# Both maxima first at the first pair, and the last two output sums one by one between the last turns

## The chip, the cores and the metric

The kernel runs on the 8 cores of one Trainium2 chip, in one launch. Each core has its own engines: TensorE (matrix products, PE in the profile; its weight loads are PEld), VectorE (DVE), ScalarE (ACT), GpSimd (POOL) and SyncE (SP), which issues the transfers. The metric is the device time of the slowest core in microseconds (us). The cores don't exchange anything.

## The reference

One step of a hybrid encoder layer (depth 1) for 1024 prompt frames and for 64 new frames of a running stream with 1024 cached ones. Attention and a short convolution read the same normalised input, and both go through one output projection:

```python
h = rmsnorm(x, norm_g)
proj = h @ w_in
q, k, v, g_a, f_pre, cb, cc, ch, g_c = jnp.split(proj, SPLIT_POINTS, axis=-1)
...
c = jnp.cumsum(logf, axis=1)
s = q.k * ATTN_SCALE + c_q - c_k ;  p = softmax(s, causal) ;  att = p @ v
...
z = cb * conv3(cc * ch)
mix = jnp.concatenate([rmsnorm(att, att_g) * jax.nn.silu(g_a),
                       rmsnorm(z, conv_g) * jax.nn.silu(g_c)], axis=-1)
out = x + mix @ w_out
```

There are 8 heads of 64, and the model's width is 1024. All is in float32; where accuracy wants it, a product is taken in three parts from a high and a low half.

## The kernel before

Each core owns 128 prompt frames and 16 slots for new frames (some 140 columns, `YC`, in all), but needs keys and values of all frames. So it first projects keys, values and forget logits for eight tiles of 128 frames, with the products for its own frames ("own blocks", `own(b)`, 24 of them, each a 128-column slice of `w_in`) and the attention of the new frames put in between. The last section, from about 161 us, is what the change touches:

- `scores(j)` makes the logits of a pair of heads, 2j and 2j+1, each 128 x 1024 in two banks of PSUM: banks 0 and 1 for the even head, 3 and 4 for the odd one.
- VectorE takes the row maximum (`top`), ScalarE the exponential with its sum (`soft`, into `prob`), VectorE divides by the sum (`scale_p`). TensorE transposes the result in two halves of four blocks (`turn_p(i)`, "turn" i, into banks 5 and 6), VectorE copies bank 5 (`p_first`), ScalarE bank 6 (`p_second`), and TensorE multiplies with the values (`weigh(j)`, once for a pair, into bank 7). `put_att` of VectorE takes that out and applies the gate.
- The output projection has 8 column blocks. Its convolution branch ("output sums on z") is spread over the loop of pairs: `out_z(j)` makes blocks 2j and 2j+1 in bank 2 (`Z_BANK`), and `put_z(j)` adds both to `y_out` in one instruction of 280 columns. Its attention branch, `out_a(n)`, comes behind the last `weigh` in the banks that `A_BANKS` lists. For three blocks the first three quarters are done early, and then the square sum for the attention's norm. VectorE then scales each sum (`y_sum`), and GpSimd adds it to `y_out`, except for the last block.
- Behind `scores(0)` TensorE makes the last two own blocks, 22 in bank 5 (`SIDE`) and 23 in bank 7, while VectorE and ScalarE work on the first pair. VectorE copies them out with `take_block`. Turn 0 writes bank 5, so it waits for the copy of block 22 and for the first division.

Every engine works its list in the order in which the code is written; semaphores couple the lists. Nothing is scheduled automatically. TensorE's order for the pairs is: `scores(j)`, turn 2j-1, `out_z(j-1)`, `weigh(j-1)`, turn 2j; behind the loop turn 7, `out_z(3)`, `weigh(3)`. SyncE's queue has all its loads issued by 161 us, then four small stores, and the output's stores at the end.

Of the kernel before, what the change touches and what calls it, by code (L numbers as in the profile page):

```python
# [14 lines left out]
ALU = mybir.AluOpType  # L15
# [10 lines left out]
NH = 8  # L26
# [3 lines left out]
CJ = CD // P  # L30
# [12 lines left out]
YC = OC - HALO  # L43
# [7 lines left out]
NOWN = 24  # L51
KINDS = [("q", j) for j in range(CJ)] + [(k, j) for j in range(CJ) for k in "ChB"] + [("g", j) for j in range(CJ)] + [
    ("a", j) for j in range(CJ)]
NOUT = DM // P
# [27 lines left out]
def build(nc, x_tiles, x_rows, x_own, w_kvf, w_blocks, w_outs, small, squares, masks,  # L82
          cached_lf, y_t, k_own, v_own, lf_own, k_new, v_new, lf_new, last_u):
    ctx = ExitStack()
    with ctx:
# [65 lines left out]
        z = put("z", [P, CJ, YC], F32)  # L151
# [68 lines left out]
        y_out = put("y_out", [P, NOUT, YC], F32)  # L220
# [10 lines left out]
        ps = ctx.enter_context(nc.psum_tensor("ps", [P, 8, 512], F32))  # L231
# [75 lines left out]
        exp_made = sem("exp_made")  # L307
# [31 lines left out]
        out_z_made = sem("out_z_made")  # L339
# [49 lines left out]


        Z_BANK = 2
        A_BANKS = [3, 4, 0, 1, 5, Z_BANK, 3, 4]

        def x_view(p):
            return xh[:, p % 2, :].rearrange("p (k s n) -> p k s n", s=2, n=P)
# [370 lines left out]
        @program.gpsimd  # L766
        def _(pool):
            pool.memset(ones_f[:, :], 1.0).then_inc(pads_made, 1)

            pool.memset(qs[:, :, :], 0.0).then_inc(pads_made, 1)  # L770
            pool.memset(lf[:, NEW, :], 0.0).then_inc(pads_made, 1)

            pool.memset(head_ones[:, :], 0.0).then_inc(pads_made, 1)
            pool.memset(run[:, :, :, :], 0.0).then_inc(pads_made, 1)
            pool.memset(run_s[:, :, :, :], 0.0).then_inc(pads_made, 1)
            pool.wait_ge(pads_made, 6)
            pool.memset(head_ones[0:HD, 0:HD], 1.0).then_inc(pads_made, 1)
            pool.memset(head_ones[HD:P, HD:P], 1.0).then_inc(pads_made, 1)
            pool.wait_ge(pads_made, 8)
            pool.memset(neg_ct_s[:, :].bitcast(F32), 0.0).then_inc(sample_c_cleared, 1)  # L780

            pool.wait_ge(own_squared, 1)
            for n, half in enumerate((CJ, 2, 1)):
                if n:
                    pool.wait_ge(own_folded, n)
                pool.tensor_tensor(own_sq[:, 0:half, :], own_sq[:, 0:half, :], own_sq[:, half:2 * half, :], ALU.add).then_inc(own_folded, 1)

            def fold(squares, folded, ready):

                for j in range(1, CJ):  # L790
                    pool.wait_ge(ready, j + 1)
                    if j > 1:
                        pool.wait_ge(folded, j - 1)
                    pool.tensor_tensor(squares[:, 0, :], squares[:, 0, :], squares[:, j, :], ALU.add).then_inc(folded, 1)

            pool.wait_ge(x_squared, NT)
            pool.memset(neg_c2[:, :, :, :], 0.0).then_inc(c_cleared, 1)
            fold(z_sq, z_folded, z_squared)

            pool.wait_ge(chunk_made, 3 * NT)  # L800
            pool.tensor_copy(sel[:, :, :], pick.unsqueeze(2).to_broadcast([P, CJ, P])).then_inc(sel_made, 1)
            pool.wait_ge(k_taken, 2 * NT)
            pool.tensor_tensor(k_out[:, :].rearrange("p (h d) -> p h d", d=HD), kn[:, LAST % 2, :].rearrange("p (h d) -> p h d", d=HD),
                               gk_row[:, :].unsqueeze(1).to_broadcast([P, NH, HD]), ALU.mult).then_inc(k_gained, 1)
            pool.memset(att_t[:, :, P:S0], 0.0).then_inc(gaps_zeroed, 1)
            pool.wait_ge(sample_put, 1)
            pool.tensor_copy(att_t[:, :, S0:YC], att_s[:, :, :]).then_inc(sample_joined, 1)
            fold(a_sq, a_folded, a_squared)
            for n in range(NOUT - 1):

                pool.wait_ge(out_z_put, n // 2 + 1)
                pool.wait_ge(y_normed, n + 1)
                pool.tensor_tensor(y_out[:, n, :], y_out[:, n, :], y_sum[:, n % 3, :], ALU.add).then_inc(y_made, 1)

        @program.vector
        def _(dve):
# [62 lines left out]
            def take_block(b):  # L879

                kind, j = KINDS[b]
                cols = own_cols(kind)
                got = ps[:, own_bank(b), 0:cols.stop - cols.start]
                dve.wait_ge(block_made, b + 1)
                if kind in "qag":
                    to = {"q": q_f, "a": ga, "g": gc}[kind]
                    dve.tensor_copy(to[:, j, :], got).then_inc(block_taken, 1)
                if kind == "C":
                    dve.tensor_copy(c_sb[:, :], got).then_inc(block_taken, 1)
                    dve.wait_ge(block_taken, b + 1)  # L890
                if kind == "h":
                    dve.tensor_tensor(u_sb[:, :], got, c_sb[:, :], ALU.mult).then_inc(block_taken, 1)
                    dve.wait_ge(block_taken, b + 1)

                    s = slice(HALO + P, HALO + P + HALO)
                    link(dve.tensor_tensor(u_sb[:, s], u_sb[:, s], past[:, j, :], ALU.add))
                    dve.tensor_copy(u_last[:, j, 0:2], u_sb[:, P:P + HALO]).then_inc(u_kept, 1)
                    dve.tensor_copy(u_last[:, j, 2:4], u_sb[:, OC - HALO:OC]).then_inc(u_kept, 1)
                    link(dve.tensor_scalar(y_cv[:, :], u_sb[:, 0:YC], tap[:, j, 0:1], None, ALU.mult))
                    for n in (1, 2):  # L900
                        link(dve.scalar_tensor_tensor(out=y_cv[:, :], in0=u_sb[:, n:n + YC], scalar=tap[:, j, n:n + 1],
                                                      in1=y_cv[:, :], op0=ALU.mult, op1=ALU.add))
                if kind == "B":
                    dve.tensor_tensor(z[:, j, :], got, y_cv[:, :], ALU.mult).then_inc(block_taken, 1)
                    dve.wait_ge(block_taken, b + 1)
# [210 lines left out]
            def scale_p(i):  # L1116

                dve.wait_ge(exp_made, i + 1)
                link(dve.reciprocal(rden[:, i:i + 1], den[:, i:i + 1]))
                dve.tensor_scalar(prob[:, i % 2, :], prob[:, i % 2, :], rden[:, i:i + 1], None, ALU.mult).then_inc(p_scaled, 1)  # L1120

            def p_first(i):

                dve.wait_ge(p_turned, 2 * i + 1)
                if i >= 4:

                    dve.wait_ge(weighed, i // 2 - 1)
                dve.tensor_copy(pt[:, i // 2 % 2, 0:CJ, i % 2, :], ps[:, 5, :].rearrange("p (b n) -> p b n", n=P)).then_inc(p_taken_dve, 1)

            def put_att(j):  # L1130

                dve.wait_ge(weighed, j + 1)
                if j == 0:
                    dve.wait_ge(gaps_zeroed, 1)
                    dve.wait_ge(sample_joined, 1)
                dve.tensor_copy(att_t[:, j, 0:P], ps[:, 7, j * P:(j + 1) * P]).then_inc(att_put, 1)
                dve.wait_ge(att_put, j + 1)
                if j == 0:
                    dve.wait_ge(gates_made, 2)
                dve.scalar_tensor_tensor(out=att_g[:, j, :], in0=att_t[:, j, :], scalar=ga_g[:, j:j + 1], in1=ga[:, j, :],  # L1140
                                         op0=ALU.mult, op1=ALU.mult).then_inc(att_gated, 1)
# [9 lines left out]

            for n in range(CJ):
                top(2 * n)
                if n == 0:
                    take_block(NOWN - 2)
                else:
                    p_first(2 * n - 1)
                top(2 * n + 1)
                if n == 0:
                    take_block(NOWN - 1)  # L1160
                scale_p(2 * n)
                if n:
                    put_z(n - 1)
                scale_p(2 * n + 1)
                p_first(2 * n)
                if n:
                    put_att(n - 1)
            p_first(NH - 1)
            put_z(CJ - 1)
            put_att(CJ - 1)  # L1170
            dve.wait_ge(a_rooted, 1)
            link(dve.reciprocal(a_inv[:, :], a_inv[:, :]))
# [18 lines left out]
        def _(pe):  # L1191
# [301 lines left out]
            def out_a_bank(n):  # L1493

                bank = A_BANKS[n]
                if bank in A_BANKS[0:n]:
                    pe.wait_ge(y_normed, A_BANKS.index(bank) + 1)
                elif bank == Z_BANK:
                    pe.wait_ge(out_z_put, CJ)
                elif bank == SIDE:  # L1500
                    pe.wait_ge(p_taken_dve, NH)
                else:
                    pe.wait_ge(exp_made, NH)
# [5 lines left out]
            for j in range(1, CJ):  # L1509
                scores(j)  # L1510
                turn_p(2 * j - 1)
                out_z(j - 1)
                weigh(j - 1)
                turn_p(2 * j)
            turn_p(NH - 1)
            out_z(CJ - 1)
            weigh(CJ - 1)

            def out_a(n, k0, k1):
# [122 lines left out]
```

## Time and profile before

| | us |
|---|---|
| median of 3 runs | 212.97 (212.87 to 213.26) |
| the profiled execution | 211.99 |
| its span on the slowest core, core 6 | 210.2 |
| spans of the 8 cores | 208.0 to 210.2 |
| TensorE busy | 199.1 |
| VectorE busy | 107.7 |
| ScalarE busy | 92.6 |
| GpSimd busy | 14.0 |

The span is from the first to the last instruction of the core; the time of an execution also has what lies around it. In the rows, PE L1454 are the turns, L1465 `weigh`, L1479 the output sums, L1234 own blocks, DVE L1113 the maxima, L1119 and L1120 the division, L887 the copy of a block, L1128 the copy of bank 5, L1149 `put_z`, ACT L729 the exponential, L738 the copy of bank 6. A TensorE row's duration has its pipeline's latency in it, so that rows overlap; the chain of waits counts from end to end.

### The profile page before, as it was taken

Reading aid. Unit: us, or ns where it says so; the run is one execution under the profiler, and the core shown is the slowest. Engines: PE = TensorE matmul, PEld = TensorE weight load, DVE = VectorE, ACT = ScalarE, POOL = GpSimd, SP = SyncE. Lnnn points to the kernel's source line nnn. Section 1 sums busy time; section 2 is a strip of 40 time slices with the busy share of each in tenths; the row PEclk is TensorE's granted clock in tenths of the full one; section 3 lists DMA queues with packets and bytes.
Section 4 is the critical chain, followed back from the end, with each engine's and each line's share of the span. In section 5 each row is a group of like instructions: output and inputs, shape, how many; then the busy total and the mean of one; then the engine's idle time right before and its main releaser. Section 6 shows DMA issues by size and latency. Waiting matters only on the chain.

```text
span 210.2 us, 3884 instructions; the slowest of 8 cores (208.0 to 210.2 us)
## 1 busy us (share of the span) xinstructions
PE 199.1 (95%) x1569; PEld 190.0 (90%) x1569; DVE 107.7 (51%) x259; ACT 92.6 (44%) x171; POOL 14.0 (7%) x34
## 2 busy tenths in 40 slices
PE   8199999899999999999999999999999889999994
PEld 7199999899999999999979999999998778888993
DVE  0286582833636643398432245105466669769342
ACT  2374563653671642422141817306375467526400
POOL 4003100000000000000000001100012000000033
PEclk9669999999999999999999999999999999999999
DMA  6989895599755345163409973069358990000003
GB/s 118 280 245 302 253 263 228 163 309 366 271 193 161 87 140 218 56 203 122 177 9 300 289 296 111 0 200 363 106 143 226 285 374 23 3 0 0 3 0 109
DMA packets 12673, 36.76 MB, mean 175 GB/s; under 512 B 1776, under 2 KB 3952, under 8 KB 12656
## 3 DMA queue, kind: packets, MB, share of 16 engines
q1 hardware_dynamic: 12656, 36.53, 54.8%
q8 instruction: 12, 0.20, 0.4%
q14 instruction: 5, 0.04, 0.1%
HBM read 35.15 MB, written 1.37 MB: 174 GB/s over the span
## 4 chain that ended last, share of the span: by engine, by line
PE 78%; DMA 13%; DVE 3%; ACT 3%; SPq 1%; issue 1%; POOLq 0%; ACTq 0%
PE ps L1234 20%; PE ps L1193 11%; PE ps L1195 11%; PE ps L1194 11%; DMA xt<-in_x_rows 8%; PE ps L1479 7%; DMA w_raw<-in_w_kvf 5%; PE ps L1465 4%; PE ps L1454 4%; PE ps L1224 2%; PE ps L1434 1%; ACT xt L550 1%; PE ps L1343 1%; PE ps L1436 1%; PE ps L1311 1%; PE ps L1438 1%
## 5 line engine op out<-in xcount | busy, mean ns | idle before, releaser
L1193 PE MATMUL ps<-w_hi,xh 128*128 128x320 f32 (+1 forms) x192 | 64.3, 335 | 5.4 <-DVE xh L834 4.6
L1194 PE MATMUL ps<-w_lo,xh 128*128 128x320 f32 (+1 forms) x192 | 62.0, 323 | 0.0
L1195 PE MATMUL ps<-w_hi,xh 128*128 128x320 f32 (+1 forms) x192 | 62.0, 323 | 0.0
L1193 PEld LDWEIGHTS ps<-w_hi,xh 128*128 128x128 f32 x192 | 36.7, 191 | 7.0 <-issue 4.9
L1194 PEld LDWEIGHTS ps<-w_lo,xh 128*128 128x128 f32 x192 | 36.8, 192 | 0.0
L1195 PEld LDWEIGHTS ps<-w_hi,xh 128*128 128x128 f32 x192 | 36.7, 191 | 0.0
L1234 PE MATMUL ps<-ho,w_raw 128*128 128x140 f32 (+1 forms) x224 | 29.1, 283 | 0.0
L1234 PEld LDWEIGHTS ps<-ho,w_raw 128*128 128x128 f32 x224 | 28.1, 189 | 0.2 <-issue 0.2
L1234 PE MATMUL ps<-ho,ring 128*128 128x140 f32 (+1 forms) x160 | 20.5, 283 | 0.0
L1234 PEld LDWEIGHTS ps<-ho,ring 128*128 128x128 f32 x160 | 20.0, 189 | 0.0
L839 DVE SCALAR_TENSOR_TENSOR w_lo<-w_raw,small_f,w_hi 128x1032 fp32r<-128x1032 f32 (+2 forms) x9 | 10.6, 1174 | 13.2 <-ACT w_hi L543 13.2
L543 ACT ACTIVATE w_hi<-w_raw,small_f 128x1032 fp32r<-128x1032 f32 (+2 forms) x9 | 9.5, 1060 | 12.6 <-DMA w_raw<-in_w_kvf 12.6
L589 ACT ACTIVATE v_sb<-ps,x_inv 128x384 f32<-128x384 f32 x8 | 4.6, 579 | 23.7 <-PE ps L1195 23.7
L829 DVE TENSOR_TENSOR xh<-xr,xh 128x1024 fp32r<-128x1024 f32 (+1 forms) x8 | 9.3, 1157 | 8.7 <-ACT xh L535 8.6
L729 ACT ACTIVATE prob<-ps,neg_max 128x1024 f32<-128x1024 f32 x8 | 8.9, 1113 | 9.9 <-DVE neg_max L1113 9.8
L1113 DVE TENSOR_REDUCE neg_max<-ps 128x1 f32<-128x1024 f32 x8 | 9.8, 1219 | 5.3 <-PE ps L1442 5.3
L550 ACT ACTIVATE xt<-xt 128x1024 f32<-128x1024 f32 x8 | 8.4, 1051 | 5.4 <-DMA xt<-in_x_rows 5.4
L851 DVE TENSOR_REDUCE k_ss<-k_sq 128x8 f32<-128x512 f32 x8 | 5.5, 682 | 9.6 <-ACT k_sq L571 9.6
L1454 PE MATMUL ps<-squares_f,prob 128*128 128x128 f32 x64 | 8.6, 277 | 1.7 <-DVE prob L1120 1.3
L571 ACT ACTIVATE k_sq<-ps 128x192 f32<-128x192 f32 x8 | 2.6, 331 | 16.6 <-PE ps L1195 16.6
L535 ACT CAST xh<-xr 128x1024 fp32r<-128x1024 f32 (+1 forms) x8 | 7.9, 986 | 3.1 <-DMA xr<-in_x_tiles 3.1
L1454 PEld LDWEIGHTS ps<-squares_f,prob 128*128 128x128 f32 x64 | 6.9, 141 | 2.6 <-DVE prob L1120 1.5
(211 smaller groups left out, 259.8 us busy)
## 6 DMA issues: line engine op xcount, KB each, us to landing
w_raw<-in_w_blocks SPq DMA_DIRECT2D x18, 512.0 KB, 7.5
ring<-in_w_blocks SPq DMA_DIRECT2D x14, 512.0 KB, 6.7
w_raw<-in_w_kvf SPq DMA_DIRECT2D x8, 516.0 KB, 7.7
xt<-in_x_rows SPq DMA_DIRECT2D x8, 512.0 KB, 6.6
outs<-in_w_outs SPq DMA_DIRECT2D x8, 512.0 KB, 11.0
xr<-in_x_tiles SPq DMA_DIRECT2D x6, 512.0 KB, 6.3
xr<-in_x_tiles SPq DMA_DIRECT2D x2, 384.0 KB, 8.7
xo<-in_x_own SPq DMA_DIRECT2D x1, 568.0 KB, 6.5
```

Source lines behind the costliest of these rows:

```text
L543: act.activation(w_hi[:, k, c0:c1], w_raw[:, k % RAW, c0:c1], ACT.Copy, scale=gx[:, k:k + 1]).then_inc(w_high_made if c1 == KVF else w_fir ...
L550: act.activation(xt[:, :], xt[:, :], ACT.Square, accum_out=x_ss[:, t:t + 1]).then_inc(x_squared, 1)
L729: act.activation(prob[:, i % 2, :], ps[:, s:s + 2, :].rearrange("p b n -> p (b n)"), ACT.Exp, bias=neg_max[:, i:i + 1], accum_out=den[:, i ...
L829: dve.tensor_tensor(v[:, ks, 1, :], x_raw(p)[:, ks, :], v[:, ks, 0, :].bitcast(F32), ALU.subtract).then_inc(x_low_made, 1)
L839: dve.scalar_tensor_tensor(out=w_lo[:, k, c0:c1], in0=w_raw[:, k % RAW, c0:c1], scalar=gx[:, k:k + 1], in1=w_hi[:, k, c0:c1].bitcast(F32), ...
L1113: dve.tensor_reduce(neg_max[:, i:i + 1], ps[:, s:s + 2, :].rearrange("p b n -> p (b n)"), AX, ALU.max, negate=True).then_inc(max_made, 1)
L1193: pe.matmul(out, a_hi, b_hi_, start=first, stop=False)
L1194: pe.matmul(out, a_hi, b_lo_, start=False, stop=False)
L1195: return pe.matmul(out, a_lo, b_hi_, start=False, stop=last)
L1234: m = pe.matmul(out, w[:, k, :], ho[:, k, cols], start=k == 0, stop=k == KD - 1)
L1454: m = pe.transpose(ps[:, 5 + g, n * P:(n + 1) * P], prob[:, i % 2, b * P:(b + 1) * P], ident)
L1479: m = pe.matmul(out, w[:, n % 2, k, :], src[:, k, :], start=k == 0, stop=k == CJ - 1)
```

## The change

At the first pair, VectorE takes the second maximum right behind the first, then copies block 22, divides the first head's exponentials, and only then copies block 23 and divides the second's. For the other pairs its order is as it was.

`out_z(3)` is taken apart. Its first block (6) is made behind turn 6 in bank 2; its second (7) behind turn 7, in bank 0, which the even heads' logits have left. VectorE adds them in two instructions of 140 columns, one ahead of its copy for turn 7 and one behind it. The attention branch's blocks 2 and 3 change banks (0 and 1 become 1 and 0), and block 3 waits for the add out of bank 0. GpSimd's condition has a new term that is zero for all blocks of its loop.

```diff
         Z_BANK = 2
-        A_BANKS = [3, 4, 0, 1, 5, Z_BANK, 3, 4]
+        SIDE_Z = 0
+        A_BANKS = [3, 4, 1, SIDE_Z, 5, Z_BANK, 3, 4]
...
-                pool.wait_ge(out_z_put, n // 2 + 1)
+                pool.wait_ge(out_z_put, n // 2 + 1 + (n == NOUT - 1))
...
             for n in range(CJ):
                 top(2 * n)
-                if n == 0:
-                    take_block(NOWN - 2)
-                else:
+                if n:
                     p_first(2 * n - 1)
                 top(2 * n + 1)
                 if n == 0:
+                    take_block(NOWN - 2)
+                scale_p(2 * n)
+                if n == 0:
                     take_block(NOWN - 1)
-                scale_p(2 * n)
-                if n:
+                else:
                     put_z(n - 1)
                 scale_p(2 * n + 1)
                 p_first(2 * n)
                 if n:
                     put_att(n - 1)
+            dve.wait_ge(out_z_made, CJ)
+            dve.tensor_tensor(y_out[:, NOUT - 2, :], ps[:, Z_BANK, 0:YC], y_out[:, NOUT - 2, :], ALU.add).then_inc(out_z_put, 1)
             p_first(NH - 1)
-            put_z(CJ - 1)
+            dve.wait_ge(out_z_made, CJ + 1)
+            dve.tensor_tensor(y_out[:, NOUT - 1, :], ps[:, SIDE_Z, 0:YC], y_out[:, NOUT - 1, :], ALU.add).then_inc(out_z_put, 1)
             put_att(CJ - 1)
...
+                elif bank == SIDE_Z:
+                    pe.wait_ge(out_z_put, CJ + 1)
...
+            pe.wait_ge(out_z_put, CJ - 1)
+            project("z", NOUT - 2, ps[:, Z_BANK, 0:YC], 0, CJ).then_inc(out_z_made, 1)
             turn_p(NH - 1)
-            out_z(CJ - 1)
+            pe.wait_ge(exp_made, NH - 1)
+            project("z", NOUT - 1, ps[:, SIDE_Z, 0:YC], 0, CJ).then_inc(out_z_made, 1)
             weigh(CJ - 1)
```

VectorE's list at the first pair, before (`neg_max` is a maximum, `ga` a block's copy, `rden` and `prob` a division, `pt` the copy of bank 5):

```order
L1113 TENSOR_REDUCE neg_max<-ps 128x1
L887 COPY ga<-ps 128x140
L1113 TENSOR_REDUCE neg_max<-ps 128x1
L887 COPY ga<-ps 128x140
L1119 RECIPROCAL rden<-den 128x1
L1120 TENSOR_SCALAR prob<-prob,rden 128x1024
L1119 RECIPROCAL rden<-den 128x1
L1120 TENSOR_SCALAR prob<-prob,rden 128x1024
L1128 COPY pt<-ps 128x4x128
```

And the same place now (the lines are numbered one higher):

```order
L1114 TENSOR_REDUCE neg_max<-ps 128x1 x2
L888 COPY ga<-ps 128x140
L1120 RECIPROCAL rden<-den 128x1
L1121 TENSOR_SCALAR prob<-prob,rden 128x1024
L888 COPY ga<-ps 128x140
L1120 RECIPROCAL rden<-den 128x1
L1121 TENSOR_SCALAR prob<-prob,rden 128x1024
L1129 COPY pt<-ps 128x4x128
```

The first copy went behind the second maximum, and the first division ahead of the second copy.

TensorE's list at the last pair, before, from the last logits' mask on (`squares_f,prob` are turns, `z,outs` output sums on z, `pt,v_sb` a weighted sum, `att_g,outs` the attention branch):

```order
L1442 MATMUL ps<-future_b,ident_b 128x128 x2
L1454 MATMUL ps<-squares_f,prob 128x128 x8
L1479 MATMUL ps<-z,outs 128x140 x8
L1465 MATMUL ps<-pt,v_sb 64x128 x16
L1454 MATMUL ps<-squares_f,prob 128x128 x16
L1479 MATMUL ps<-z,outs 128x140 x8
L1465 MATMUL ps<-pt,v_sb 64x128 x16
L1479 MATMUL ps<-att_g,outs 128x140 x9
```

And now:

```order
L1446 MATMUL ps<-future_b,ident_b 128x128 x2
L1458 MATMUL ps<-squares_f,prob 128x128 x8
L1483 MATMUL ps<-z,outs 128x140 x8
L1469 MATMUL ps<-pt,v_sb 64x128 x16
L1458 MATMUL ps<-squares_f,prob 128x128 x8
L1483 MATMUL ps<-z,outs 128x140 x4
L1458 MATMUL ps<-squares_f,prob 128x128 x8
L1483 MATMUL ps<-z,outs 128x140 x4
L1469 MATMUL ps<-pt,v_sb 64x128 x16
```

The 16 turns in a row are cut in two with one output sum between them, and the other sum stands behind. (A float32 matmul here is two in the profile's counts, so that 4 are x8 there.)

## Rows read from the trace of the kernel before

**Rows 1.** The page's head and its first part: busy time of each engine.
```profile
span 210.2 us, 3884 instructions; the slowest of 8 cores (208.0 to 210.2 us)
PE 199.1 (95%) x1569; PEld 190.0 (90%) x1569; DVE 107.7 (51%) x259; ACT 92.6 (44%) x171; POOL 14.0 (7%) x34
```

**Rows 2.** Chain of waits in order of time, 163 to 199 us: start, us, what.
```profile
163.72 3.88 PE ps L1234 x32
...
168.04 0.77 DVE prob L1120
...
168.85 1.09 PE ps L1454 x8
...
172.20 0.88 PE ps L1454 x8
...
176.89 1.02 PE ps L1454 x8
...
192.82 0.60 PE ps L1454 x4
...
193.44 0.70 DVE pt L1128
...
194.28 1.06 PE ps L1454 x8
195.34 1.91 PE ps L1479 x16
197.25 1.90 PE ps L1465 x32
```

**Rows 3.** Timeline of VectorE: start, us, line, operation, out<-in [idle before <-releaser].
```profile
163.70 1.23 DVE L1113 TENSOR_REDUCE neg_max<-ps 128x1 f32<-128x1024 f32 x1 [0.80 <-PE ps L1442]
165.72 0.30 DVE L887 COPY ga<-ps 128x140 f32<-128x140 f32 x1 [0.80 <-PE ps L1234]
165.94 1.21 DVE L1113 TENSOR_REDUCE neg_max<-ps 128x1 f32<-128x1024 f32 x1
...
172.18 1.22 DVE L1113 TENSOR_REDUCE neg_max<-ps 128x1 f32<-128x1024 f32 x1 [1.93 <-PE ps L1442]
173.32 0.68 DVE L1128 COPY pt<-ps 128x512 f32<-128x512 f32 x1
173.92 1.21 DVE L1113 TENSOR_REDUCE neg_max<-ps 128x1 f32<-128x1024 f32 x1
...
205.34 0.30 DVE L1180 TENSOR_TENSOR y_sum<-ps,a_inv 128x140 f32<-128x140 f32 x1 [0.34 <-PE ps L1479]
```

**Rows 4.** Timeline of ScalarE over the first two pairs, with the same columns.
```profile
164.96 1.11 ACT L729 ACTIVATE prob<-ps,neg_max 128x1024 f32<-128x1024 f32 x1 [3.66 <-DVE neg_max L1113]
165.97 0.19 ACT L729 ACTIVATION_READ_ACCUMULATOR prob<-ps,neg_max 128x1 f32 x1
...
170.58 1.28 ACT L753 ACT_TABLE_LOAD   x1
...
172.56 1.28 ACT L754 ACT_TABLE_LOAD   x1
...
173.97 1.10 ACT L729 ACTIVATE prob<-ps,neg_max 128x1024 f32<-128x1024 f32 x1
...
175.06 0.58 ACT L738 COPY pt<-ps 128x512 f32<-128x512 f32 x1
```

**Rows 5.** Timeline of TensorE's weight loads at turn 0, with the same columns.
```profile
168.84 0.86 PEld L1454 LDWEIGHTS ps<-squares_f,prob 128*128 128x128 f32 x8 [1.46 <-DVE prob L1120]
```

**Rows 6.** Timeline around the sample branch's turns behind an own block.
```profile
126.17 2.07 PE L1234 MATMUL ps<-ho,w_raw 128*128 128x140 f32 x16
...
127.96 0.92 PEld L1329 LDWEIGHTS ps<-squares_f,p_s 128*128 128x128 f32 x8
128.08 1.04 PE L1329 MATMUL ps<-squares_f,p_s 128*128 128x128 f32 x8
```

**Rows 7.** One stretch: length, busy us (count) of PE, PEld, DVE, ACT, POOL; PEclk, DMA share, GB/s.
```profile
172.00:173.00 1.00, 1.00 (x11) 1.00 (x12) 0.82 (x1) 0.98 (x2) 0.00 (x0) 1.00 0.97 344
```

## The prediction

> **What bounds the kernel now.** I read the head of the page first, then the chain of waits over the last 60 us, then each engine's timeline there. The span is 210.2 us and TensorE is busy for 95% of it [rows 1], so only time in which TensorE stands still can be won without taking work away. The chain [rows 2] shows where it stands still behind the projection: in two places. After the two block products that follow the first scores, the chain leaves TensorE at 167.60, passes through VectorE (block copy, reciprocal, division of the first exponentials) and returns at 168.85. At the last turns it leaves TensorE at 193.42 (192.82 + 0.60), passes through VectorE's copy of bank 5, and returns at 194.28. Everywhere else from 163.72 on it is TensorE behind TensorE, up to the last sums. These two places are where the diff works.
>
> **First place, before.** VectorE takes the first maximum at 163.70, waits for block 22, copies it (165.72), and only then takes the second maximum (165.94) [rows 3]. Both score tiles were ready at 163.7, so that maximum was held back by the copy ahead of it in the queue. The copy of block 23 waits for TensorE until 167.60, and the first division is queued behind it although its exponential was done at 166.16 (165.97 + 0.19) [rows 4]. The first turn needs that division.
>
> **First place, after, step by step.** The second maximum follows the first at the pace that the rows show, 1.14 us from start to start (172.18 to 173.32) [rows 3]: 163.70 + 1.14 = 164.84. The copy of block 22, whose product ends about 165.66 (163.72 + half of 3.88 [rows 2]), starts at 164.84 + 1.14 = 165.98. It holds the queue for 0.22 us (165.72 to 165.94 [rows 3]), so the reciprocal starts when its exponential is in, 166.20. The division starts 0.19 us later and takes 0.77 [rows 2]: it ends at about 167.16. TensorE finishes block 23 at 167.60, so 0.44 us of cover is left, and TensorE should not wait at all. One cost is hidden here: the first exponential (164.96 to 166.07) now runs beside the second maximum. The second pair already does this, with the exponential at 173.97 beside the maximum at 173.92, and there they took 1.10 and 1.21 us, as in the other pairs [rows 3, 4]. I cost it at nothing.
>
> What leaves the path is bounded from two sides. TensorE's own standstill is 167.60 to 168.85, 1.25 us. But a turn that has waited also fills its pipeline anew: it holds the chain for 1.09 us, while a turn that follows other work without a wait holds it for 0.88 (172.20) [rows 2]. The nearest row for eight turns of this shape right behind a block product is in the sample branch: product end 128.24, last turn's end 128.08 + 1.04 = 129.12, so 0.88 us on the chain [rows 6]. That gives 168.85 + 1.09 - 167.60 - 0.88 = **1.46 us**; the weight loads' row says the same, 1.46 us idle ahead of the first turn [rows 5]. I take 1.46, since both near rows agree, and keep 1.25 as the other end.
>
> For that the weight loads must run ahead: in the sample branch the first one starts at 127.96, 0.28 us before the product ends [rows 6]. Here that is 167.60 - 0.28 = 167.32, and the division ends at 167.16: 0.16 us of cover, thin, and if it fails the price is at most the 0.21 us between the two ends. The Trainium skill ("TensorE: Matmul & The Clock Gate", Part 2: What happens when you issue a matmul) says that weight loads are pulled ahead of matmuls still in flight, into the background buffer. By that rule the full 1.46 us come back; without it 1.25 would.
>
> **What is queued behind.** The copy of block 23 starts at 167.63 as before, so the second division and the first copy of turned probabilities come out at 168.8 and 169.4. They are wanted ahead of the second turn, which now starts near 170.74 (172.20 - 1.46): over 1 us of cover. The scores of the second pair want both exponentials; the second one now starts right behind the first and ends near 167.3, against a need at 168.48. ScalarE's copy of the first turn waits on TensorE, so it, two table loads and the third exponential move earlier with it. TensorE's first weighted sum wants ScalarE's copy (175.06 + about 0.58 = 175.64 [rows 4]) at its second half, 172.20 + 0.88 + 1.91 + 0.95 = 175.94: only 0.30 us of cover, but both ends move by the same 1.46.
>
> **Second place.** Before, from the start of turn 6 to the start of the last weighted sum the chain takes 192.82 to 197.25 = 4.43 us: turns, a wait, turns, and 16 matmuls of the two output sums in 1.91 us [rows 2]. After, one output sum (half of the 16, 0.955 us) stands in the wait and the other behind turn 7. Turn 6 without the cut is 1.02 us; the row of the turn at 176.89 [rows 2] has the same place behind a weighted sum. Turn 7 now comes behind a running sum, so 0.88. Sum: 1.02 + 0.955 + 0.88 + 0.955 = 3.81, a gain of **0.62 us**. The lower end is TensorE's idle time alone, 194.28 - (192.82 + 1.02) = 0.44. I take 0.62 for the same reason as above. The cover: VectorE's copy for turn 7 is out at 194.14 (193.44 + 0.70), against 194.80 when the inserted sum ends. The sum's bank was emptied by the add in front; the other sum takes bank 0, whose exponential is long done.
>
> This edit splits one add of VectorE into two and puts one of them in front of the last copy of bank 5. A 140-column add out of PSUM takes 0.30 us (205.34 [rows 3]). It can start at 194.83 and is over at 195.13, while the copy behind it cannot start before half of turn 7 is done, 194.80 + 0.44 = 195.24. So it costs nothing. The copy ends near 195.95, and the last weighted sum wants it at about 196.63. The second add needs the second sum at 196.63 and is over 1.6 us before VectorE's next work, the weighted sum's copy. Bank 0, which the fourth sum of the attention branch takes, is empty before that branch begins. Two more waits on TensorE are already met. GpSimd's changed count is never different within its loop. Nothing moves on SyncE's queue.
>
> **Sum.** 1.46 + 0.62 = 2.08 us. The tail behind the last weighted sum is paced by TensorE and moves as a whole. Span 210.2 -> 208.1 us; the profiled execution 211.99 -> 209.91. The median of the runs is 212.97, 0.98 above that execution; I take the gain from it: **210.89 us** (0.98% less).
>
> **Rivals.**
> - *The gaps go, the pipeline fills stay.* TensorE does not wait, but weights don't load ahead: 1.25 + 0.44 = 1.69 us, **211.28**. For it: 0.16 us of cover at the first place; against: rows 5 and 6.
> - *Only the first edit pays.* The add in front of the last copy is late, and the last weighted sum waits for that copy instead. Price: what the second place gains, 0.62, so **211.51**. It decides from 0.68 us of lateness on; the row's 0.30 us for such an add speaks against it.
> - *ScalarE takes the wait over.* The two table loads (170.58 and 172.56, 1.28 us each [rows 4]) now start near 169.1 and 171.1, while transfers keep the DMA engines full (share 0.97 even at 172 to 173 [rows 7]). If they stretch, the first weighted sum waits. The cover is 0.30 us; 1.76 us of stretch eats the first gain, leaving 0.62: **212.35**.
> - *The same, worse: slower.* From 2.38 us of stretch on, the kernel is slower than before; with 2.9 us, more than two loads stretched to twice their length, it is **213.5**. Against both: the second load in the trace of before already ran beside a share of 0.97 and took 1.28 like the other.
> - *The change doesn't do what it says*: another wait holds the first turn (the copy of block 22, its second condition). The sum then is near nothing, **212.97**. The copy of 22 comes only 0.26 us later than before, at 166.0, well ahead of 167.6.
>
> **Chances.** Forecast 0.58; fills stay 0.22; only the first edit 0.07; ScalarE's wait 0.06; no effect 0.04; slower 0.03. A measurement of this kernel can tell about 0.2% from no change, 0.43 us, so faster means below 212.54: 0.58 + 0.22 + 0.07 + 0.06 = 0.93; same 0.04; slower 0.03. The range takes in the first three cases, 0.87 together: from 210.5, the forecast less the 0.4 us by which runs of before differ (212.87 to 213.26), to 211.8, the third case and 0.3 us.
>
> **What would show it.** Right: no idle time ahead of the first turn; the second maximum at about 1.14 us behind the first; the first division over before block 23 is; turn 7 without idle time, one output sum on each side of it; everything from the last weighted sum on earlier by 2.1 us. If each gap is gone but turns still hold the chain for 1.09 us, the first rival is right. A wait of the first weighted sum for ScalarE's copy, or table loads over 1.28 us, would show the third or fourth. The forecast is wrong if either turn still waits, or if idle time of TensorE appears elsewhere behind 163.7 us.

## The result and the profile after

The changed kernel took **210.38 us** (median of 4 runs, 210.04 to 210.68) against 212.92 (4 runs, 212.48 to 213.26). The ratio is 0.9881, 95% interval 0.9858 to 0.9905: faster by 1.2%. That is 0.12 us below the low end of my range of 210.5 to 211.8, so the prediction missed. The profiled execution took 210.44 us. All times here and below are of runs in the chip's faster state; two of the 13 runs of `e3_last_turns` and two of the 12 of `e4_no_move` fell into a slower one (236.24 to 240.76 us) and are left out.

The page of the changed kernel; it answers to [rows 1]:

```profile
span 208.6 us, 3886 instructions; the slowest of 8 cores (205.8 to 208.6 us)
## 1 busy us (share of the span) xinstructions
PE 199.5 (96%) x1569; PEld 190.9 (92%) x1569; DVE 106.9 (51%) x260; ACT 92.8 (44%) x171; POOL 14.9 (7%) x34
```

The chain of waits of the changed kernel on its slowest core, core 4 (start, us, what; lines are 4 higher, so L1238 are block products, L1458 turns, L1483 output sums, L1469 weighted sums). It answers to [rows 2]:

```profile
164.25 3.87 PE ps L1238 x32
168.12 0.87 PE ps L1458 x8
...
171.25 0.88 PE ps L1458 x8
...
191.88 1.02 PE ps L1458 x8
192.90 0.95 PE ps L1483 x8
193.85 0.87 PE ps L1458 x8
194.73 0.96 PE ps L1483 x8
195.68 1.90 PE ps L1469 x32
```

VectorE has left the chain at both places. Turn 0 follows the block products with nothing between, at 0.87 us where it was 1.09 behind a wait. At the last turns the four pieces last 1.02 + 0.95 + 0.87 + 0.96 = 3.80 us, where there were 4.43. The timeline of no core shows idle time of TensorE from 158 us to its last matmul.

VectorE of the changed kernel at the first pair and at the last turns; it answers to [rows 3]:

```profile
164.23 2.36 DVE L1114 TENSOR_REDUCE neg_max<-ps 128x1 f32<-128x1024 f32 x2 [0.80 <-PE ps L1446]
166.50 0.29 DVE L888 COPY ga<-ps 128x140 f32<-128x140 f32 x1
...
166.93 0.75 DVE L1121 TENSOR_SCALAR prob<-prob,rden 128x1024 f32<-128x1024 f32 x1
...
193.89 0.30 DVE L1170 TENSOR_TENSOR y_out<-ps,y_out 128x140 f32<-128x140 f32 x1
194.33 0.69 DVE L1129 COPY pt<-ps 128x512 f32<-128x512 f32 x1
195.72 0.30 DVE L1173 TENSOR_TENSOR y_out<-ps,y_out 128x140 f32<-128x140 f32 x1 [0.70 <-PE ps L1483]
```

Counted from the start of the block products (164.25), the two maxima run back to back, the copy of block 22 starts 2.25 us in (forecast 165.98 - 163.72 = 2.26), and the division is over after 3.43 us (forecast 3.44). The first of the two adds is done at 194.19, and the copy behind it still has to wait for its turn.

ScalarE of the changed kernel over the first two pairs; it answers to [rows 4]:

```profile
165.49 1.11 ACT L730 ACTIVATE prob<-ps,neg_max 128x1024 f32<-128x1024 f32 x1 [3.66 <-DVE neg_max L1114]
...
166.62 1.11 ACT L730 ACTIVATE prob<-ps,neg_max 128x1024 f32<-128x1024 f32 x1
...
169.63 1.28 ACT L754 ACT_TABLE_LOAD   x1
...
171.62 1.28 ACT L755 ACT_TABLE_LOAD   x1
```

The first exponential beside the second maximum takes 1.11 us as before, and both table loads 1.28.

The weight loads of turn 0 in the changed kernel; it answers to [rows 5]:

```profile
167.84 0.91 PEld L1458 LDWEIGHTS ps<-squares_f,prob 128*128 128x128 f32 x8
```

They start 0.28 us ahead of the products' end at 168.12, as in [rows 6].

For what follows I count a **section** on each core: from the start of the products of blocks 22 and 23 to the start of the last add to `y_out`. Before it is 44.03 us on core 6 (163.56 to 207.59) and 44.03 to 44.05 on all cores. After it is 41.93 on all 8 (core 4: 164.09 to 206.02). **The section lost 2.10 us; I had said 2.08.** The medians differ by 2.54. The question for the runs is where the other 0.44 us come from.

### The profile page after: what moved, and what is told of

It is laid out like the page before. It is cut to its first block, busy times and chain, and to the rows that moved or that the text cites. A ratio compares the mean times of both kernels' runs of the same rounds, so it can differ in the third digit from the quotient of the medians.

```text
span 208.6 us, 3886 instructions; the slowest of 8 cores (205.8 to 208.6 us)
## 1 busy us (share of the span) xinstructions
PE 199.5 (96%) x1569; PEld 190.9 (92%) x1569; DVE 106.9 (51%) x260; ACT 92.8 (44%) x171; POOL 14.9 (7%) x34
## 4 chain that ended last, share of the span: by engine, by line
PE 79%; DMA 12%; ACT 3%; DVE 2%; POOL 2%; SPq 1%; issue 1%; POOLq 0%; ACTq 0%
PE ps L1238 20%; PE ps L1197 11%; PE ps L1199 11%; PE ps L1198 11%; PE ps L1483 7%; DMA xo<-in_x_own 4%; DMA xt<-in_x_rows 4%; PE ps L1469 4%; PE ps L1458 4%; DMA xr<-in_x_tiles 3%; PE ps L1228 2%; POOL scratch L787 2%; PE ps L1438 1%; ACT xt L551 1%; PE ps L1347 1%; PE ps L1440 1%
## 5 line engine op out<-in xcount | busy, mean ns | idle before, releaser
L1238 PE MATMUL ps<-ho,w_raw 128*128 128x140 f32 (+1 forms) x224 | 29.0, 282 | 0.0
L1238 PEld LDWEIGHTS ps<-ho,w_raw 128*128 128x128 f32 x224 | 28.2, 189 | 0.0
L1238 PE MATMUL ps<-ho,ring 128*128 128x140 f32 (+1 forms) x160 | 20.5, 283 | 0.0
L1238 PEld LDWEIGHTS ps<-ho,ring 128*128 128x128 f32 x160 | 20.0, 189 | 0.0
L600 ACT CAST kt_hi<-ps 128x512 fp32r<-128x512 f32 x8 | 4.7, 586 | 9.9 <-PE ps L1228 9.9
L798 POOL MEMSET neg_c<- 128x1024 f32 x1 | 1.0, 959 | 105.4 <-ACT xt L551 105.4
```

The costliest lines, as they stand in the source:

```text
L1238: m = pe.matmul(out, w[:, k, :], ho[:, k, cols], start=k == 0, stop=k == KD - 1)
```

## The experiments

### The whole change again, its two halves, and a change that moves nothing

`e1_both` is the changed kernel, unaltered.

> The changed kernel once more, unaltered. I measure the section as the time from the start of the products of blocks 22 and 23 to the start of the last add to y_out on the slowest core: 163.56 to 207.59 = 44.03 us before, 164.09 to 206.02 = 41.93 after, 2.10 less. Theory A: these 2.1 us are all that the change does, and the 0.4 us more by which the medians differed (212.92 and 210.38) are scatter in when the slowest core gets to the section. Then the section is 41.9 again and the time is 2.1 us (1.0%) under before, ratio near 0.990. Theory B: the change also makes something ahead of the section faster (two more instructions move the program's code). Then the ratio stays at 0.988.

`e2_first_place` has the first edit alone:

```diff
 # the kernel before
-                if n == 0:
-                    take_block(NOWN - 2)
-                else:
+                if n:
                     p_first(2 * n - 1)
                 top(2 * n + 1)
                 if n == 0:
+                    take_block(NOWN - 2)
+                scale_p(2 * n)
+                if n == 0:
                     take_block(NOWN - 1)
-                scale_p(2 * n)
-                if n:
+                else:
                     put_z(n - 1)
```

> The kernel before with VectorE's new order at the first pair alone; the output sums on z stay as they were. My sum: 1.46 us less, section 42.57, ratio near 0.993. Rival (the gaps go, the pipeline fills stay): 1.25 us less, section 42.78.

`e3_last_turns` is the changed kernel with exactly this piece turned back.

> The changed kernel with VectorE's old order at the first pair: only the last two output sums on z are taken apart. My sum: 0.62 us less, section 43.41, ratio near 0.997. Rival (fills stay): 0.44 us less, section 43.59. If the two edits hand each other something, the savings of this and the run before don't add up to 2.10.

`e4_no_move`:

```diff
 # the kernel before
-        A_BANKS = [3, 4, 0, 1, 5, Z_BANK, 3, 4]
+        A_BANKS = [3, 4, 1, 0, 5, Z_BANK, 3, 4]
...
+            pe.wait_ge(out_z_put, CJ - 1)
             turn_p(NH - 1)
+            pe.wait_ge(exp_made, NH - 1)
             out_z(CJ - 1)
```

> The kernel before with the two new waits of TensorE and banks 0 and 1 exchanged, but no work moved: as many instructions more on TensorE as the change brings. Theory A: nothing, section 44.03, same time within 0.2%. Theory B (the code's place makes the part ahead of the section faster): 0.4 us (0.2%) less with the same section.

| kernel | ratio to before (95%) | median us | section us, all cores | its saving |
|---|---|---|---|---|
| before | 1 | 212.38 (23 runs, 211.64 to 213.48) | 44.03 to 44.05 | |
| e1_both | 0.9891 (0.9875 to 0.9908) | 210.24 | 41.93 to 41.94 | 2.10 |
| e2_first_place | 0.9927 (0.9913 to 0.9941) | 211.06 | 42.56 to 42.57 | 1.47 |
| e3_last_turns | 0.9965 (0.9950 to 0.9980) | 211.78 | 43.40 to 43.42 | 0.62 |
| e4_no_move | 1.0008 (0.9994 to 1.0022) | 212.53 | 44.03 to 44.05 | 0 |

The ratios are not exactly the quotients of the medians (0.9899, 0.9938, 0.9972 and 1.0007), but these lie within the intervals.

The chain of `e2_first_place` (core 0) keeps the old wait at the last turns, and has none at the first place:

```profile
168.16 0.87 PE ps L1454 x8
...
191.91 0.60 PE ps L1454 x4
...
192.53 0.70 DVE pt L1128
...
193.37 1.06 PE ps L1454 x8
```

The chain of `e3_last_turns` (core 4) is the reverse:

```profile
168.93 0.76 DVE prob L1121
...
169.74 1.09 PE ps L1458 x8
...
193.71 1.02 PE ps L1458 x8
194.74 0.96 PE ps L1483 x8
195.69 0.87 PE ps L1458 x8
```

So the two edits pay 1.47 and 0.62 us, to a hundredth what I had worked out, and hand each other nothing: 1.47 + 0.62 = 2.09. The rival in which the pipeline fills stay (1.25 and 0.44) is out. `e4_no_move` speaks against theory B: it has two more waits on TensorE and the banks exchanged, though not VectorE's additional add (the profile counts 3884 instructions, as before, and 3886 for the changed kernel), and neither the section nor the time moved beyond the interval. The median of `e3_last_turns`, which does have 3886, lies 0.60 us under before, no more than its section's 0.62.

Theory A, that the section's 2.1 us are all the change does, stands. The kernel before has a median of 212.38 over 23 runs, and my base of 212.97, from three other runs, lies 0.59 higher. The changed kernel repeats within 0.14 us (210.38 and 210.24). Against 212.38, 210.24 is 2.14 us less. The ratio of 0.9891 is 2.3 us, with an interval from 2.0 to 2.7 that holds the section's 2.10; its low edge is near it, so a few tenths beyond the section are not excluded.

### Which half of the first edit pays

`e5_maxima_only` has both maxima first, but both copies ahead of the divisions:

```diff
 # the kernel before
-                if n == 0:
-                    take_block(NOWN - 2)
-                else:
+                if n:
                     p_first(2 * n - 1)
                 top(2 * n + 1)
                 if n == 0:
+                    take_block(NOWN - 2)
                     take_block(NOWN - 1)
                 scale_p(2 * n)
```

> Half of the first edit on the kernel before: both maxima first, then the copies of blocks 22 and 23, then the divisions. If the queue order behind block 23 is what cost the time, nothing is gained: the first division still starts behind a copy that TensorE releases at the end of block 23, section 44.03. Rival (the late second maximum was the cause, and the two divisions come as soon as ScalarE is done): 1.46 us less, 42.57.

`e6_division_only` keeps the copy of block 22 between the maxima:

```diff
 # the kernel before
                 top(2 * n + 1)
+                scale_p(2 * n)
                 if n == 0:
                     take_block(NOWN - 1)
-                scale_p(2 * n)
-                if n:
+                else:
                     put_z(n - 1)
```

> The other half on the kernel before: the copy of block 22 stays between the maxima, but the first division goes ahead of the copy of block 23. The second maximum starts 2.24 us behind the first, the reciprocal 1.14 after it, the division ends 0.19 + 0.77 later, 4.34 us from the first maximum's start, against 5.11 before (163.70 to 168.81). So 0.77 us less with the pipeline filled anew: section 43.26, 0.45 us idle left ahead of turn 0 and 1.09 us for the turn. Rival (only both together pay): 44.03.

These two kernels and the two of the next section ran once each, beside one run of before of 212.66 us: 212.11, 211.27, 210.78 and 211.02. Single times settle nothing at this size, so I go by the sections, which repeat to 0.03 us.

The chain of `e5_maxima_only` (core 2) at the first place:

```profile
163.63 3.88 PE ps L1233 x32
...
167.54 0.30 DVE ga L887
...
167.95 0.76 DVE prob L1120
...
168.76 1.09 PE ps L1453 x8
```

And that of `e6_division_only` (core 0), where the chain runs over block 22's copy and the second maximum:

```profile
165.54 0.30 DVE ga L887
165.85 1.13 DVE neg_max L1113
...
167.08 0.76 DVE prob L1120
...
167.89 1.09 PE ps L1454 x8
```

The sections are 44.04 and 43.25, forecast 44.03 and 43.26. Taking the maxima first is worth nothing by itself, since the division stays behind a copy that TensorE releases at 167.51. The division's place is worth 0.78 us by itself. The last 0.69 us to 1.47 come only when both are done: behind the wait for block 23 stood the late maximum, and the other way round.

### How late the first division may be

`e8_late_2` and `e9_late_3` put two and three spare copies between the copy of block 22 and the first division; they do work that the kernel does not need.

```diff
 # the changed kernel; [0:3] in e9_late_3
                 if n == 0:
                     take_block(NOWN - 2)
+                    for spare in (c_sb, u_sb, y_cv)[0:2]:
+                        dve.tensor_copy(spare[:, 0:YC], z_inv[:, :])
                 scale_p(2 * n)
```

> The changed kernel with two spare copies of 140 columns between the copy of block 22 and the first division, some 0.2 us each: they delay the division by about 0.4 us, past the 0.16 us of cover that I worked out for the weight loads, to about the end of block 23. If a turn that has waited fills its pipeline anew (0.21 us), the section is 41.93 + about 0.25 = 42.2, with turn 0 at 1.09 us on the chain. If only the wait itself counts, 41.95 to 42.0 with 0.88.

> The same with three spare copies, 0.6 us: the division ends about 0.2 us behind block 23. With the fill 41.93 + 0.21 + 0.25 = 42.4; without it 42.2. The difference to the run with two is then about 0.2 us, one copy, in either theory: from here on lateness costs one for one.

VectorE, then the chain, of `e8_late_2` (core 6):

```profile
166.65 0.23 DVE L1161 COPY c_sb<-z_inv 128x140 f32<-128x140 f32 x1
166.79 0.23 DVE L1161 COPY u_sb<-z_inv 128x140 f32<-128x140 f32 x1
...
167.13 0.75 DVE L1121 TENSOR_SCALAR prob<-prob,rden 128x1024 f32<-128x1024 f32 x1
```

```profile
164.19 3.87 PE ps L1240 x32
168.06 0.97 PE ps L1460 x8
```

The chain of `e9_late_3` (core 2), whose division ends at 167.84 (167.09 + 0.75):

```profile
167.88 0.02 issue
167.90 1.09 PE ps L1460 x8
```

A spare copy holds the queue for 0.14 us, not the 0.2 that I had put, so both divisions end earlier than I had meant. The sections are 42.02 to 42.05 and 42.16 to 42.18, some 0.11 and 0.24 over 41.93. In `e8_late_2` the division ends at 167.88, 0.18 us ahead of the products' end at 168.06; in `e9_late_3` 0.04 ahead of it. Taken from the 0.28 us by which the weight loads run ahead, these leave 0.10 and 0.24: the cost, both times.

The later divisions fit the same line: in `e6_division_only` TensorE stands idle for 0.48 us before 167.89, so the products end at 167.41 and the division 0.43 behind them at 167.84, which gives 0.71 where 0.69 was lost (43.25 against the 42.56 of `e2_first_place`), and in `e5_maxima_only` at 167.51 and 168.71, which gives 1.48 where 1.48 was lost (44.04).

So the fill of 0.21 us is no step that a turn pays in full once it waits, as I had expected of `e8_late_2` (42.2 and a turn of 1.09 us; it was at most 42.05, and 0.97). It is part of a lateness that costs one for one, counted from about 0.28 us ahead of the products' end; no run lies between 0.44 and 0.18 us ahead. The two expectations of `e9_late_3` differed in the same step: 42.4 with it, 42.2 without, and it was 42.16 to 42.18, with a division earlier than meant.

In the changed kernel the division ends at 167.68, 0.44 ahead: 0.16 us of cover, the figure of the prediction. The Trainium skill ("TensorE: Matmul & The Clock Gate", Part 2: What happens when you issue a matmul) has weight loads pulled ahead of matmuls in flight; the 0.28 us agree with that.

### The part ahead of the section

What is left between the cores, in the profiles up to here, is when a core gets to the section. In the profile of `e1_both`, the second of the changed kernel, two cores had no fall of the granted clock; the view of all cores, one of these and the slowest:

```profile
core 1: 205.1 us, clock 1.000
...
core 7: 208.4 us, clock 0.984
```

These two had come to the section at 160.5 us, the slowest at 163.8. But core 5 of the same profile came at 160.4 with a clock of 0.86 over 8 to 20 us. I tried whether filling TensorE's idle time before its first x tile (3.5 us in the profile after) makes all cores early:

```diff
 # e10_warm_24: the changed kernel; e11_warm_32: 32; e12_before_warm_24: the kernel before, 24
-WARM = 12
+WARM = 24
```

> The changed kernel with 24 instead of 12 idle-filling matmuls ahead of the first products (WARM). What is left between runs and cores is when a core reaches the section: 160.4 to 164.4 us in the profiles so far. Cores whose granted clock stayed at 1.00 over 8 to 20 us (cores 1 and 6 of the changed kernel's second profile) got there at 160.5, cores at 0.72 there mostly at 163 to 164; ahead of the fall TensorE had idled 3 us or more for its first x tile. Theory C: the clock is the cause. 12 more of them (24 in the rows, 0.11 us each at the upper level) end about 8 to 9 us, the clock stays up, the slowest core reaches the section by 162.5, and the time falls to about 208.5 (ratio 0.981). Rival D: the late x tile itself is the cause and the clock only goes with it: the clock stays up, but the slowest core still comes at 163.5 to 164, ratio 0.989 as without.

> The same with 32: they end about 9.7 to 10.9 us, later than the first x tile comes on the early cores (8 us). Theory C: the clock stays up on all cores, and the late end costs early cores up to 2 us, which are not the slowest; time as with 24 or up to 0.5 us more. Rival D: slower than with 12, where the end of the idle-filling work lies behind the tile.

> The kernel before with 24 of them. The two savings lie in different places, so whatever e10_warm_24 gains over the changed kernel's 0.989 this should gain over 1: ratio 0.992 by theory C, 1.000 by rival D. Its section stays 44.03.

| kernel | ratio to before (95%) | median us | section us | slowest core's arrival us |
|---|---|---|---|---|
| before, beside these | 1 | 212.31 (29 runs) | | |
| e10_warm_24 | 0.9958 (0.9936 to 0.9979) | 211.36 | 41.93 | 164.7 |
| e11_warm_32 | 0.9945 (0.9923 to 0.9968) | 211.27 | 41.93 | 163.8 |
| e12_before_warm_24 | 1.0056 (1.0035 to 1.0077) | 213.87 | 44.04 | 165.0 |

The busy time over 8 to 20 us, first core 7 of `e1_both`, with the clock's fall, and then core 7 of `e10_warm_24` (stretch, length, PE busy, PEclk, DMA share, GB/s):

```profile
8.00:20.00 12.00, 9.65 (x44) 0.72 0.97 295
```

```profile
8.00:20.00 12.00, 10.72 (x66) 1.00 1.02 316
```

The clock stays at its upper level of 2.4 GHz, where in `e1_both` it was at 1.2 for part of the stretch. And yet this core comes at 164.7, no earlier than without. The busy share of its DMA engines is 1.02, and it has waits later on, the longest for weights. TensorE of `e10_warm_24`, core 7, the waits that follow:

```profile
22.95 0.51 PE L1281 MATMUL ps<-scratch,ones_f 128*128 128x142 f32 x2 [0.79 <-POOL scratch L787]
32.76 0.41 PE L1197 MATMUL ps<-w_hi,xh 128*128 128x320 f32 x1 [0.70 <-DVE w_lo L840]
...
44.94 2.15 PE L1238 MATMUL ps<-ho,w_raw 128*128 128x140 f32 x16 [1.37 <-DMA w_raw<-in_w_blocks]
```

In `e11_warm_32` the clock was 1.00 over this stretch on all 8 cores, and four of them still came at 163.5 to 163.8; core 7, the slowest:

```profile
8.00:20.00 12.00, 12.00 (x85) 1.00 1.01 300
```

The profile after shows that a core can come early although its clock fell. Here are core 1, which came first of all (161.24), and core 4, which came last (164.09):

```profile
8.00:20.00 12.00, 11.19 (x54) 0.74 1.00 314
```

```profile
8.00:20.00 12.00, 10.72 (x51) 0.72 0.97 301
```

Theory C, that the clock's fall makes a core late, falls: the clock fell alike on both, and lifting it does not make a core early. Where the lateness builds up can be seen in the profile after. A later group of block products starts like this on core 4 and on core 1:

```profile
50.48 2.07 PE L1238 MATMUL ps<-ho,w_raw 128*128 128x140 f32 x16
```

```profile
47.65 2.07 PE L1238 MATMUL ps<-ho,w_raw 128*128 128x140 f32 x16
```

That is 2.83 us apart, and at the section they are 2.85 apart (164.09 and 161.24): all of it arises in the first 50 us. Up to 50 us the timeline of core 4 shows waits for VectorE and GpSimd of 0.23, 0.74 and 0.54 us behind its first x tile, that of core 1 none, and core 4's x tile itself came 0.47 us later (9.18 and 8.71). That the loads set all this is supported by the wait for `w_raw` above, but that is another kernel, and no run changed the loads, so it is not shown.

Rival D, in which the late x tile is the cause, put the slowest core at 163.5 to 164 and `e10_warm_24` at 0.989. The arrivals are 163.8 in one kernel, but 164.7 and 165.0 in the others, and all three kernels are slower, by some 0.6%, than the same kernels with 12 (0.9958 and 0.9945 against 0.9891, and 1.0056 against 1). Each arrival is of one execution; that of `e11_warm_32` took 210.41 us, the second fastest of its 12.

Why more of this work costs 1 us is open too, but not all of it lies ahead of the section. On the slowest core of `e12_before_warm_24` (core 3) the last add starts at 209.00 and the span ends at 212.6, 3.6 us later, where it is 2.6 to 2.9 on every core of the kernels with 12. And the time of a run is 1.72 to 1.82 us over the longest span of its cores in all 29 runs of before, but up to 2.74 in `e10_warm_24` and 2.89 in `e12_before_warm_24`.

## Why the prediction missed

- **What bounds the kernel.** Right: TensorE, with two gaps behind VectorE. Both are gone.
- **First place, 1.46 us.** Right: 1.47, in `e2_first_place`. The maxima side by side with the exponential cost nothing, the second exponential came right behind the first, and the choice of 1.46 over 1.25 held. The half edits gave 0 and 0.78 as the queue order says.
- **Weight loads run ahead, 0.16 us of cover.** Right in the changed kernel: no wait. The price of missing it is not a step of up to 0.21 us but grows with the lateness: 0.10 us in `e8_late_2`, and 0.24 in `e9_late_3`, where the division still ended 0.04 us ahead of the products.
- **Second place, 0.62 us.** Right: 0.62 in `e3_last_turns`. The split add had room on both sides.
- **What is queued behind; ScalarE.** Right: table loads 1.28 us, no new wait of TensorE.
- **Sum, 2.08 us.** Right for the section, 2.10.
- **The base, 212.97 us, and the range around it: this step failed.** I subtracted the gain from the median of three runs and took their spread of 0.4 us for all that a median can be off. The same kernel gives 212.38 over 23 runs and 212.31 over 29, on two chips; which chip gave the first runs is not on record. From 212.38 the same gain would have given 210.30, and 210.38 and 210.24 were measured. The low end of 210.5 left no room for a base that is too high. A warning stood in the trace that I had: spans of the cores of 208.0 to 210.2 us, although the section is the same on all to 0.02 us. The time follows the latest of 8 arrivals, and these differ from run to run. But only 3 of the 23 runs are at 212.87 or more, and all three of my base were, so this scatter alone is an unlikely cause. What else put the base high stays open.
- **The profiled execution, 209.91 us.** Missed too, at 210.44: the slowest core came to the section 0.53 us later than in the profile before (164.09 against 163.56). I had put nothing for a change in arrival.

## What to carry to other kernels

An in-order queue makes a wait of whoever stands behind it: ask of every instruction that waits for another engine what behind it is already ready and wanted elsewhere; where two such waits stand in a row, removing one alone may pay nothing. Work with no deadline, like half an output sum, is best cut to the length of the gap and placed in it, and a gap on TensorE can be worth more than its idle time: here 1.46 us for 1.25, and 0.62 for 0.44. And look at how far the cores' arrivals spread before setting a range: an exact saving in one section says little about the end figure if the base is three runs of a maximum over 8 cores.

## What the runs showed that I had not expected

- Sections of 44 us agree to 0.02 us over 8 cores and between executions, while the arrival at the section spreads from 160.4 to 165.0 us over the profiles, and the one difference between two cores that was followed up (2.85 us) arises in the first 50 us.
- The price of a late input starts about 0.28 us before the engine would stand still, which is how far the weight loads run ahead: 0.10 and 0.24 us of cost with an input that was still 0.18 and 0.04 us early.
- With 24 idle-filling matmuls the granted clock stayed at its upper level over 8 to 20 us on core 7, and the time got 0.7% longer than with 12 (ratios 0.9958 and 0.9891).
